# Moving the decayed HGRN queries from VectorE to GpSimd in a two-layer hybrid backbone

## What was changed

The two products of an HGRN item, QSB times EP into Qm, leave VectorE's program. GpSimd's program gets them, with the same operands and the same semaphore, as one call for each direction, right ahead of the key product of that direction in every variant of the slot. Nothing else is moved. In the diff below the removed calls on VectorE are shown in two of nine places and the new calls on GpSimd in three of eight; the others are of the same form.

```diff
-            def gated_queries(l, t):
-                j = Slot(t).hgrn_gate
-                if j is None:
-                    return
-                b = ORDER1[l][j % 5]
-                o = head_outputs_before(l, j)
-                if o is not None:
-                    vw.wait_ge(s["o"], C("o", o))
-                vw.wait_ge(s["pj_dve"], C("pj_dve", ("q", l, j)))
-                for d in range(2):
-                    vw.wait_ge(s["ep"], C("ep", (l, j, d)))
-                    ve.tensor_tensor(out=blk(Qm[d], b), in0=QSB[j % 2], in1=EP[d], op=ALU.mult).then_inc(s["Qm"], 1)
-
...
                     output_silu(l, t)
                     chain_steps(l, t, 3, 5, 8)
-                    gated_queries(l, t)
                     chain_steps(l, t, 2, 0, 1)
                     masks(l, t)
...
                     centred_values(l, t)
                     chain_steps(l, t, 3, 7, 8)
-                    gated_queries(l, t)
                     chain_steps(l, t, 2, 0, 6)
                     ada_tiles(l, t)
...
+            def gated_queries(l, t, d):
+                j = Slot(t).hgrn_gate
+                if j is None:
+                    return
+                b = ORDER1[l][j % 5]
+                o = head_outputs_before(l, j)
+                if o is not None:
+                    gw_.wait_ge(s["o"], C("o", o))
+                gw_.wait_ge(s["pj_dve"], C("pj_dve", ("q", l, j)))
+                gw_.wait_ge(s["ep"], C("ep", (l, j, d)))
+                po.tensor_tensor(out=blk(Qm[d], b), in0=QSB[j % 2], in1=EP[d], op=ALU.mult).then_inc(s["Qm"], 1)
+
...
                 elif t % 10 == 1:
...
                     load_ada(l, t)
+                    gated_queries(l, t, 0)
                     gated_keys(l, t, 0)
                     decay_sums(l, t, 2)
+                    gated_queries(l, t, 1)
                     gated_keys(l, t, 1)
                     rotated(l, t)
                     output_scale(l, t)
...
                     clamps(l, t, 0)
                     slot_loads(l, t)
                     rotated(l, t)
+                    gated_queries(l, t, 0)
                     gated_keys(l, t, 0)
+                    gated_queries(l, t, 1)
                     gated_keys(l, t, 1)
                     state_copies(l, t, 3)
                     clamps(l, t, 1)
...
                     load_ada(l, t)
                     clamps(l, t, 1)
                     rotated(l, t)
+                    gated_queries(l, t, 0)
                     gated_keys(l, t, 0)
                     slot_loads(l, t)
                     decay_sums(l, t, 3)
                     decay_sums(l, t, 2)
+                    gated_queries(l, t, 1)
                     gated_keys(l, t, 1)
                     output_scale(l, t)
```

## The program it belongs to

```python
def chunk_scan(q, k, v, logf, s0):            # chunks of 64 tokens
    ...
        bcum = jnp.cumsum(gc, axis=-2)
        ...
        o = jnp.einsum("bhts,bhsv->bhtv", A, vc) + jnp.einsum("bhtd,bhdv->bhtv", qc * jnp.exp(bcum), S)
        b_last = bcum[..., -1:, :]
        S = jnp.exp(b_last)[..., 0, :, None] * S + jnp.einsum("bhsd,bhsv->bhdv", kc * jnp.exp(b_last - bcum), vc)
...
def hgrn_gate(z, lb):
    f = lb + (1.0 - lb) * jax.nn.sigmoid(z)
    logf = jnp.log(jnp.maximum(f, GATE_FLOOR))
    k = (1.0 - lb) * jax.nn.sigmoid(-z)
...
def token_mixers(h, p, s0_h, s0_r, pos):
    ...
    o_a, S_a = bidirectional_scan(heads(jax.nn.silu(qa), H_A), k_f, k_b, heads(ia, H_A), lg_f, lg_b, s0_h)
    o_a = head_norm(o_a, p["hgrn_norm"], center=False) * jax.nn.silu(ga)
```

## The kernel as it stood

| | before |
|---|---|
| median of 3 runs | 2542.49 us (2540.64 to 2544.57) |
| profiled execution | 2547.08 us, span of its slowest core 2546.0 us |
| TensorE busy, whole span | 2253.7 us, 89% |
| VectorE busy | 1385.1 us, 54% |
| ScalarE busy | 1288.0 us, 51% |
| GpSimd busy | 752.1 us, 30% |
| 300 to 500 us (slots of layer 0): TensorE, VectorE, ScalarE, GpSimd busy | 174.78, 160.27, 145.62, 134.91 us |
| chain that ended last | TensorE 69%, VectorE 8%, ScalarE 8%, issue 8%, DMA 5%, GpSimd 1% |

### Its profile

How to read it: one execution, slowest core, us unless ns; L and a number is a source line. 1 busy time by engine, 2 the same in 40 slices (tenths; PEclk the granted TensorE clock), 3 DMA queues, 4 the chain that set the end, 5 groups by cost and what they waited for, 6 DMA issues and landing times.

```text
span 2546.0 us, 48230 instructions; the slowest of 8 cores (2513.3 to 2546.0 us)
## 1 busy us (share of the span) xinstructions
PE 2253.7 (89%) x15852; PEld 1174.7 (46%) x15852; DVE 1385.1 (54%) x2727; ACT 1288.0 (51%) x2112; POOL 752.1 (30%) x858
## 2 busy tenths in 40 slices
PE   2688898887699999999996989898879999999997
PEld 1355555555344444444444555555534444444443
DVE  3777878787414342424326888888842424242422
ACT  4867677786524333333318686868762313232321
POOL 0357667676200000000004677777630000000000
PEclk9789899999899999999998999999989999999998
DMA  8657676766465656564532847476446565655453
GB/s 253 142 94 112 105 104 110 116 118 105 142 204 174 202 186 198 186 191 157 182 109 74 130 89 139 89 136 107 95 142 211 171 215 169 219 167 187 152 184 122
DMA packets 138931, 381.26 MB, mean 150 GB/s; under 512 B 12544, under 2 KB 34304, under 8 KB 136512
## 3 DMA queue, kind: packets, MB, share of 16 engines
q1 hardware_dynamic: 110752, 298.73, 37.1%
q0 software_dynamic: 27936, 79.44, 21.5%
HBM read 421.37 MB, written 74.19 MB: 195 GB/s over the span
## 4 chain that ended last, share of the span: by engine, by line
PE 69%; DVE 8%; ACT 8%; issue 8%; DMA 5%; POOL 1%; DVEq 0%; SPq 0%; ACTq 0%; POOLq 0%
PE pj L1011 61%; DVE u_s L2123 3%; PE pj L1053 3%; DMA rh_s<-ada_w 2%; DMA rh_s<-w_up_b 2%; PE pO L1167 1%; ACT hT_s L1509 1%; DMA tn_s<-ada_w 1%; ACT rh_s L1668 1%; PE pj L1072 1%; DMA rh_s<-w_out_b 1%; ACT L1668 1%; PE pO L1156 1%; DVE am_s L2533 1%; PE pP L1094 1%
## 5 line engine op out<-in xcount | busy, mean ns | idle before, releaser
L1011 PE MATMUL pj<-hT_s,rh_s 128*128 128x512 bf16 x3520 | 770.3, 381 | 21.3 <-ACT hT_s L1509 12.0
L1011 PEld LDWEIGHTS pj<-hT_s,rh_s 128*128 128x128 bf16 x3520 | 345.4, 98 | 441.5 <-issue 31.8
L2628 DVE TENSOR_TENSOR rh_s<-pj,u_s 128x512 bf16<-128x512 f32 x220 | 152.2, 692 | 570.4 <-PE pj L1011 503.7
L1011 PE MATMUL pj<-rh_s 128*128 128x512 bf16 x1760 | 382.8, 379 | 1.9 <-DVE rh_s L2628 1.9
L1967 ACT ACTIVATE u_s<-pj 128x512 f32<-128x512 f32 x220 | 130.7, 594 | 467.9 <-PE pj L1011 467.6
L1011 PEld LDWEIGHTS pj<-rh_s 128*128 128x128 bf16 x1760 | 172.0, 98 | 210.0 <-issue 2.8
L2123 DVE SCALAR_TENSOR_TENSOR u_s<-u_s,g_s,pP 128x128 f32<-128x128 f32 x624 | 214.0, 343 | 58.1 <-PE pP L1094 13.8
L1011 PE MATMUL pj<-hT_s,hw_s 128*128 128x512 bf16 x960 | 226.8, 386 | 13.2 <-ACT hT_s L1509 7.5
L1011 PE MATMUL pj<-hT_s,rr_s 128*128 128x512 bf16 x640 | 158.5, 394 | 10.5 <-issue 3.6
L1011 PE MATMUL pj<-hT_s,gw_s 128*128 128x512 bf16 x640 | 155.5, 387 | 5.1 <-DVE rh_s L2223 2.4
L2547 DVE SCALAR_TENSOR_TENSOR rr_s<-pj,small_s,rr_s 128x512 f32<-128x512 f32 x96 | 72.1, 751 | 157.8 <-PE pj L1011 157.8
(11 more groups left out here) (192 smaller groups left out, 3545.6 us busy)
## 6 DMA issues: line engine op xcount, KB each, us to landing
rh_s<-w_up_b SPq DMA_DIRECT2D x220, 512.0 KB, 3.6
rh_s<-w_down_b SPq DMA_DIRECT2D x80, 704.0 KB, 4.0
w_up_b<-w_up POOLq DMA_DIRECT2D x44, 512.0 KB, 8.2
tn_s<-ada_w POOLq DMA_DIRECT2D x80, 256.0 KB, 6.4
rh_s<-w_out_b SPq DMA_DIRECT2D x40, 512.0 KB, 4.0
rr_s<-xT SPq DMA_DIRECT2D x8, 2048.0 KB, 12.6
ro_s<-rope SPq DMA_DIRECT2D x32, 512.0 KB, 7.9
w_down_b<-w_down POOLq DMA_DIRECT2D x16, 704.0 KB, 9.0
```

The source lines that it names most:

```text
L1011: i = pe.matmul(po[:, :], lhsT=w[:, kc, :], rhs=src[:, kc, :], start=(kc == 0), stop=(kc == nk - 1))
L2628: ve.tensor_tensor(out=act[:, j, :], in0=pu[:, :], in1=gate[j % 2], op=ALU.mult).then_inc(s["pj_dve"], 1)
```

## Forecast, written ahead of the run

The prediction took the slots as bound by TensorE's work plus its waits for banks and operands. About a quarter of 38 us of waiting for VectorE, some 9 us, returns, less 1 us for GpSimd's lateness: 2534 us, range 2508 to 2562.

## Timing with the edit

Slower: a run takes 1.5% more time than it did.

The change makes the kernel slower: 2586.52 us median of 5 runs, against 2543.71 us for the kernel before on the same chip; the ratio is 1.0149, with a 95% interval of 1.0119 to 1.0179, or about 38 us.

The account below looks back on a forecast made before the run.

Parts of the forecast that it names:

- VectorE is relieved of 2.4 us an item: On VectorE, 40 items each lose two products of 0.913 us plus 0.28 us of waiting; some 9 us reach TensorE.
- A query product costs GpSimd as much as a key product: On GpSimd, each of the two added passes an item should cost 1.11 us, as the key product does.
- The product starts one exponential earlier: GpSimd idled 1.0 us before each key product; starting about 0.65 us earlier, each query product adds about 0.45 us net.
- The output scale has 1.2 us of idle time before it: On GpSimd, idle time of 48.4 / 40 = 1.2 us before the output scale should mostly absorb the added 0.9 us an item.
- GpSimd's lateness costs 1 us: GpSimd's lateness behind the new products was expected to take 1 us from the gain.
- The strongest other outcome named: A fifth of 2.2 us an item reaches TensorE through GpSimd's later work: 18 us, 2560 us; scans may stretch; slower 0.30.

## Afterwards

### Why the prediction was wrong

The forecast was 2534 us, slightly faster; measured were 2586.52 us, 1.49% slower (1.19 to 1.79%). The main cause is that GpSimd had too little idle time ahead of its key products and none behind them in the HGRN slots, so that all its later work there came later, and the other engines, TensorE in the end, waited for it. With the products replaced by passes that read nothing but make GpSimd even a little later (the key product ends 2.42 us behind the second exponential, against 2.22 us in the changed kernel and 1.43 us before), and with two held VectorE instructions freed, the kernel was still 1.00% slower than before (0.64 to 1.37%). With shorter passes of the same kind (1.81 us) it was as fast as before, 0.9990 (0.9975 to 1.0004). With one short pass in place of each product, GpSimd nearly on time (1.46 us) and nothing freed, it was 0.21% faster (0.03 to 0.39%). All kernels with such passes compute a query part of zero, and what that alone does to the time was not separated.

The steps, one by one:

- VectorE is relieved of 2.4 us an item, of which some 9 us reach TensorE. The direction was right. With one short memset instead of each product, which takes the work off VectorE and costs GpSimd 0.53 us instead of 1.24, the gain is 5 us (0.8 to 10 us by the interval), so the forecast was about double, though just inside the interval. One reading under it was wrong: the product of 0.71 us that was taken as one beside no GpSimd work lay beside the end of a key product and a small GpSimd subtraction (128x8), which took 0.67 us there and takes 0.20 us elsewhere. The hold goes both ways.
- A query product costs GpSimd as much as a key product, 1.11 us. It took 1.24 us in the mean: 1.25 us or more (median 1.29) in the forward direction, 1.09 us in the median in the backward one.
- The product starts one exponential earlier, and each adds 0.45 us net. The mechanism was right: GpSimd's idle time ahead of the key products went from 37.5 us to nothing. The second-exponential-to-key time grew by 0.79 us, close to the 0.9 us an item of the forecast.
- The output scale has 1.2 us of idle time before it, so GpSimd absorbs the rest. This is the step that failed. The 1.2 us was an average over all slots of a layer. In the slots with products the mean idle time ahead of the output scale was 0.00 to 0.16 us; the total came from the retention slots (1.8 to 2.6 us in two of five) and the last slots of the layer, one of them with 10 us. The stretch of a row was wider than the stretch of the change.
- GpSimd's lateness costs 1 us. It costs about 26 us: with the copy and the scaling freed, the changed kernel was 0.81% (0.51 to 1.10%) or 21 us slower than before, and the relief of 5 us is in that. On one core ScalarE's waits for GpSimd's clamps of the gates, of which it takes the logarithm, went from 7.0 to 13.9 us, TensorE's for the keys from 5.0 to 11.1 and for VectorE's query gate, the product that finishes a projected query, from 21.9 to 36.4; with one memset instead of each product they were 3.1, 6.3 and 24.6. VectorE's waits for the output scale went from 24.6 to 51.3 us, but they were 46.8 us with the one memset too, in a kernel that was faster than before: that doubling says little of the loss, probably because a VectorE with less to do comes to the wait earlier.
- The strongest other outcome named was this lateness, with 18 us and 2560 us, and the stretch of VectorE's scans. The mechanism was right and its size too small. The hold on VectorE was expected on the wrong instructions. The scans did grow, by 17.5 us in sum, but no time of the kernel could be put down to them with certainty. What cost time were the copy of a start state (0.86 to 1.54 us in the mean of the cores, up to 5.4) and the scaling of four means (0.22 to 1.03 us): with both in a form that GpSimd doesn't hold, the changed kernel went from a ratio of 1.0149 to 1.0081, 17 us. A likely reason, looked at in one place only, is that they stand ahead of work that TensorE waits for: behind a copy of 5.21 us TensorE was idle for 2.98 us.

The account: 5 us gained by the relief, about 26 us lost by lateness, about 17 us by the hold on two instructions, 38 us in all. Each of these has an uncertainty of some 5 to 10 us. The price of the hold is that of the changed kernel: in kernels with memsets in place of the products the same two forms brought 9 us. The kernel before was not run with the two forms, so a few us of the 17 may be time that it could have gained as well. Some 10 us of the two losses may belong to the reads of the products rather than to either; the runs don't settle that.

The hold itself is seen in the rows: VectorE's forms with one operand in PSUM (0.34 us for a chain step, beside GpSimd or not), its reductions (0.69 us) and its one-column scalings never grew, while scans, copies and wider scalings did. By the Trainium skill, "SBUF — State Buffer", section "Who interferes with whom", VectorE's second port pair is GpSimd's only one, and an instruction with two SBUF inputs, or a copy or `tensor_scalar` in a two-port mode, contends for it while a reduction doesn't; for the two SBUF inputs it names only GpSimd instructions that read SBUF. The trace agrees: scans beside nothing but memsets took 0.69 us, as without any GpSimd work, and 1.38 us in the mean beside GpSimd's other passes in the changed kernel. The same page's section "Summary: rules for kernel authors" says that the second one to issue blocks until the first finishes. Here the measurement says more: the copy that began 0.22 us into a GpSimd pass was held through that pass and the three long ones that followed without a gap, 5.21 us in all. So the hold can last for several passes. It need not: the same copy in the kernel before was let go 0.08 us behind the first pass, after 0.97 us, though the next followed without a gap.

### What to carry to other kernels

Idle time ahead of an instruction is slack for a change only in the slots where the change acts: take it from a window of just those slots, and look in the timeline whether the engine has a gap between the new work and the next thing that another engine waits for. Here a mean of 1.2 us was zero where it was needed. Work moved from VectorE to GpSimd was paid twice here, once as lateness in GpSimd's own order and once in VectorE's copies and scalings of SBUF operands, which can be held through several GpSimd passes in a row; a reduction over an axis of one element (0.27 us) copies without that wait. When a cost is imitated with other instructions, compare how late the imitation makes the next one before believing the time: eight memsets (1.55 us) looked like proof of the opposite until 29 of them (2.43 us) reached the delay of the products (2.22 us). A wait that grows is not yet a loss: look whether it also grows in a variant that is not slower.

### What was not expected of the hardware

- The copy of 128x128 f32 took between 0.20 and 5.4 us, and the scaling of 128x4, which takes 0.17 us alone, up to 4.43 us: the size of an instruction says nothing of how long it can be held.
- On GpSimd the same multiplication of 128x512 f32 took 1.25 us or more (median 1.29) on one direction's buffers and 1.09 us in the median on the other's. The difference of EP with itself took 1.04 us in the median. What makes the difference between the buffers was not tried.
- GpSimd's memsets overlap: eight of 128x64, with 0.15 us each in the trace, took 0.76 us together, sixteen of 128x32 1.03 us, and 29 of 128x18 1.46 us. Counted one by one, the eight would have been 1.2 us.
